# Decoder block on eight cores: the first loads reordered and cut, the past tokens' features in a part of their own, three warming products instead of six

**Trace summary.** The page is one execution under the profiler, slowest core; times in us unless marked ns, Lnnn a source line. Parts: engine busy times, 40 slices in busy tenths (PEclk is TensorE's granted clock), DMA queues, the critical chain, the costliest instruction groups (busy, mean ns, idle before and its releaser), DMA issues.

```text
span 410.2 us, 5849 instructions; the slowest of 8 cores (408.2 to 410.2 us)
## 1 busy us (share of the span) xinstructions
PE 398.4 (97%) x2291; PEld 331.9 (81%) x2291; DVE 316.9 (77%) x457; ACT 269.0 (66%) x364; POOL 0.8 (0%) x6
## 2 busy tenths in 40 slices
PE   7999999999999999989999999999999999999994
PEld 3888888987777777767799897989988788888883
DVE  1699767378987848798865689874469999999985
ACT  3694713265745495867794658885567877788772
POOL 0000000000000000000000000000000000000000
PEclk9999999999999999999999999999999999999998
DMA  8987360079972935755669998999448999999931
GB/s 185 335 294 280 102 209 2 2 201 316 342 270 103 307 104 201 210 205 206 207 223 298 336 344 304 296 276 333 141 177 297 300 336 330 332 353 344 347 123 51
DMA packets 16011, 98.64 MB, mean 240 GB/s; under 512 B 2288, under 2 KB 2544, under 8 KB 5104
## 3 DMA queue, kind: packets, MB, share of 16 engines
q1 hardware_dynamic: 15552, 97.55, 71.5%
q10 hardware_dynamic: 432, 0.73, 0.7%
HBM read 97.74 MB, written 0.52 MB: 240 GB/s over the span
## 4 chain that ended last, share of the span: by engine, by line
PE 82%; DVE 10%; DMA 5%; ACT 1%; issue 1%; SPq 0%; DVEq 0%; ACTq 0%
PE bank L1157 22%; PE bank L1159 22%; PE bank L1158 21%; DVE w_lo L720 6%; DMA raw<-in_weights 5%; PE bank L1145 5%; PE bank L1431 2%; PE bank L1432 2%; PE bank L1433 2%; PE bank L1357 1%; PE bank L1384 1%; PE bank L1531 1%; PE bank L1511 1%; ACT w_hi L363 1%; PE bank L1296 1%
## 5 line engine op out<-in xcount | busy, mean ns | idle before, releaser
L720 DVE TENSOR_TENSOR w_lo<-raw,w_hi 128x1024 fp32r<-128x1024 f32 x168 | 196.7, 1220 | 40.8 <-ACT w_hi L363 39.5
L363 ACT ACTIVATE w_hi<-raw 128x1024 fp32r<-128x1024 f32 x168 | 167.8, 1054 | 38.8 <-PE bank L1159 20.9
L1157 PE MATMUL bank<-w_hi,own_hi 128*128 128x512 f32 x208 | 83.9, 403 | 1.6 <-DVE w_lo L720 0.9
L1159 PE MATMUL bank<-w_hi,own_lo 128*128 128x512 f32 x208 | 81.3, 391 | 0.0
L1158 PE MATMUL bank<-w_lo,own_hi 128*128 128x512 f32 x208 | 81.2, 390 | 0.0
L1157 PEld LDWEIGHTS bank<-w_hi,own_hi 128*128 128x128 f32 x208 | 39.1, 188 | 11.6 <-DVE gates L974 1.7
L1159 PEld LDWEIGHTS bank<-w_hi,own_lo 128*128 128x128 f32 x208 | 39.0, 188 | 8.5
L1158 PEld LDWEIGHTS bank<-w_lo,own_hi 128*128 128x128 f32 x208 | 39.2, 188 | 7.2
L1157 PE MATMUL bank<-w_hi,act_hi 128*128 128x512 f32 (+1 forms) x120 | 43.1, 359 | 0.2 <-DVE w_lo L714 0.2
L1159 PE MATMUL bank<-w_hi,act_lo 128*128 128x512 f32 (+1 forms) x120 | 42.5, 354 | 0.0
L1158 PE MATMUL bank<-w_lo,act_hi 128*128 128x512 f32 (+1 forms) x120 | 42.4, 354 | 0.0
(11 more groups left out here) (192 smaller groups left out, 596.5 us busy)
## 6 DMA issues: line engine op xcount, KB each, us to landing
raw<-in_weights SPq DMA_DIRECT2D x84, 1024.0 KB, 8.8
x_feat<-in_x_turned SPq DMA_DIRECT2D x8, 384.0 KB, 11.9
gates<-in_gate_bias SPq DMA_DIRECT2D x1, 1024.0 KB, 9.6
raw<-in_weights SPq DMA_DIRECT2D x1, 768.0 KB, 9.4
gain<-in_g_mem SPq DMA_DIRECT2D x1, 512.0 KB, 15.7
gain<-in_g_cross SPq DMA_DIRECT2D x1, 512.0 KB, 15.8
mem_tile<-in_mem SPq DMA_DIRECT2D x1, 512.0 KB, 12.1
xn<-in_mem SPq DMA_DIRECT2D x1, 512.0 KB, 13.1
```

Source lines behind the costliest of these rows:

```text
L363: act.activation(w_hi_t[c % W_RING][:, cols], raw[RAW_SLOT[c]][:, cols], ACT.Copy).then_inc(w_hi, 1)
L720: dve.tensor_tensor(w_lo_t[c % W_RING][:, cols], raw[RAW_SLOT[c]][:, cols], w_hi_t[c % W_RING][:, cols].bitcast(F32), ALU.subtract).then_i ...
L1157: pe.matmul(dst, hi, whi, start=first, stop=False)
L1159: return pe.matmul(dst, lo, whi, start=False, stop=last)
```

**Old kernel.**

| before | value |
|---|---|
| times of the kernel, two runs | 432.4 and 412.52 us, median 422.46 us |
| profiled execution | 412.0 us, span of its slowest core 410.2 us |
| PE busy | 398.4 us, 97% |
| DVE busy | 316.9 us, 77% |
| ACT busy | 269.0 us, 66% |
| DMA | 98.64 MB, mean 240 GB/s |
| ACT, near part of a block, 128x640 | 0.82 us each |
| ACT and DVE, past part of a block, 128x128 | 0.39 and 0.35 us each |
| ACT, half a chunk of weights, 128x1024 | 1.05 us each |
| DVE, half a chunk of weights, 128x1024 | 1.22 us each |
| granted TensorE clock, 0 to 60 us | 1.00 of 2.4 GHz |

**Computes.**

```python
def rmsnorm(x, g):
    xf = x.astype(jnp.float32)
    y = xf * lax.rsqrt(jnp.mean(xf * xf, axis=-1, keepdims=True) + EPS)
    return (y * g.astype(jnp.float32)).astype(x.dtype)

def mixer_sublayer(x, positions, g_mix, w_in, b_gate, sink, w_branch_a, w_branch_b, w_out):
    h = rmsnorm(x, g_mix)
    proj = jnp.einsum('bsd,de->bse', h, w_in)
    # split of proj into q/k/v of three dilation groups, q/k/v of a window attention, gates
    ...
    return x + jnp.einsum('bsd,de->bse', merged, w_out)

def reference(...):
        x = mixer_sublayer(...)
        x = cross_sublayer(...)     # attention to 256 memory tokens
        x = mlp_sublayer(...)       # x + relu(h @ w_1)^2 @ w_2
    return rmsnorm(x, g_final)
```

**Patch.** The first step of `V1` gets what it needs in three transfers: the weight piece (256 KB), the first three token tiles of feature block 0 (192 KB), the other two tiles (128 KB, not needed until tile 3). The rest of chunk 0 comes in two transfers, before and after feature block 1. The feature blocks are loaded without the past tokens; these come in one transfer after block 7, and their gain, split and squares are done once for all blocks (VectorE multiplies, ScalarE rounds, VectorE subtracts, ScalarE squares, VectorE sums over the blocks). TensorE's sums of squares wait for that (`past_sum`). Warming products: three instead of six, and the two behind the first weights are gone.

```diff
-WARM, WARM_COLS = 6, 448
-FILL, FILL_COLS = 2, 288
-FIRST_TURNS = 6
+WARM, WARM_COLS = 3, 448
+FIRST_TURNS, FIRST_TILES = 6, 3
...
             def load_features(k):
-                sy.dma_start(x_feat[k][:, :], x_turned[k * P:k * P + P, :]).then_inc(xf_in[k], 16)
+                sy.dma_start(x_feat[k][:, :], x_turned[k * P:k * P + P, 0:NEAR_TOKENS]).then_inc(xf_in[k], 16)
...
-            load_features(0)
-            load(raw[0][:, 0:NCOL], weights[0][:, 0:NCOL], first_in)
+            split = FIRST_TILES * P
+            load(raw[0][:, FIRST_PARTS[0]], weights[0][:, FIRST_PARTS[0]], first_in)
+            load(x_feat[0][:, 0:split], x_turned[0:P, 0:split], xf_in[0])
+            load(x_feat[0][:, split:], x_turned[0:P, split:NEAR_TOKENS], xf_rest_in)
+            load(raw[0][:, FIRST_PARTS[1]], weights[0][:, FIRST_PARTS[1]], second_in)
             load_features(1)
-            load(raw[0][:, NCOL:CW], weights[0][:, NCOL:CW], raw_in[0])
+            load(raw[0][:, FIRST_PARTS[2]], weights[0][:, FIRST_PARTS[2]], raw_in[0])
             load_features(2)
             load_features(3)
             load_chunk(1)
             for k in range(4, KD):
                 load_features(k)
+            load(past_raw[:, :, :], x_turned.rearrange("(k p) t -> p k t", p=P)[:, :, NEAR_TOKENS:], past_in)
             load_chunk(2)
...
+            first_hi_part(0)
             act.wait_ge(mix_in, 16)
-            features_hi(0, NEAR_PART)
-            first_hi_part(0)
-            features_hi(0, PAST_PART)
+            features_hi(0, slice(0, FIRST_TILES * P))
+            features_hi(0, slice(FIRST_TILES * P, NEAR_TOKENS), xf_rest_in)
+            first_hi_part(1)
             features_hi(1)
-            first_hi_part(1)
             first_hi_part(2)
...
             for k in range(4, KD):
                 features_square(k)
+            act.wait_ge(past_mul, 1)
+            act.activation(past_hi[:, :, :], past_gain[:, :, :], ACT.Copy).then_inc(past_hi_out, 1)
+            act.activation(past_raw[:, :, :], past_raw[:, :, :], ACT.Square).then_inc(past_sq, 1)
             split_hi(2)
             root(G_X)
...
+            act.wait_ge(past_split, 1)
             for t in range(NEAR):
                 value_out(v1[:, t, :], bank[t][:, :], t, V1 + 1, t + 1 if t < NEAR - 1 else None)
...
             for k in range(3, KD):
                 add_squares(k)
+            dve.wait_ge(past_in, 16)
+            dve.tensor_tensor(past_gain[:, :, :], past_raw[:, :, :], g_col[:, :].unsqueeze(2).broadcast_to([P, KD, P]), ALU.mult)\
+                .then_inc(past_mul, 1)
+            dve.wait_ge(past_hi_out, 1)
+            dve.tensor_tensor(past_lo[:, :, :], past_gain[:, :, :], past_hi[:, :, :].bitcast(F32), ALU.subtract)\
+                .then_inc(past_split, 1)
+            dve.wait_ge(past_sq, 1)
+            dve.tensor_reduce(x_sq[:, NEAR_TOKENS:], past_raw[:, :, :].rearrange("p k c -> p c k"), AX_X, ALU.add)\
+                .then_inc(past_sum, 1)
             split_lo(2)
             rsqrt(G_X)
...
-            pe.wait_ge(first_in, 16)
-            for n in range(FILL):
-                pe.matmul(bank[7][:, 0:FILL_COLS], zeros[:, 0:P], zeros[:, P:P + FILL_COLS], start=True, stop=True)
-
...
             for k in range(FIRST_TURNS):
-                pe.wait_ge(xf_lo, 2 * k + 1)
+                pe.wait_ge(xf_lo, k + 2 if k else 1)
                 pe.wait_ge(*((w_lo_v, 1), (first_lo, 1), (w_lo_v, 2), (w_lo_v, 2), (w_lo_v, 3), (w_lo_v, 3))[k])
                 for t in range(NEAR):
+                    if k == 0 and t == FIRST_TILES:
+                        pe.wait_ge(xf_lo, 2)
                     ins = near_step(k, t)
...
                 if t == 1:
 
                     pe.wait_ge(sq_added, KD - 1)
+                    pe.wait_ge(past_sum, 1)
                     for i in range(TILES):
```

More of the change, by code:

```diff
@@ L206, in hybrid_block @@
             "region_near", 2 * NEAR * NCOL, [("k1T", F32, 4, NEAR_TOKENS), ("v1", F32, NEAR, NCOL)],
-            [("kx", F32, KD, MEM), ("vx", F32, 2, D)], [(f"x_feat{k}", F32, NEAR_TOKENS + P) for k in range(4, KD)])
+            [("kx", F32, KD, MEM), ("vx", F32, 2, D)], [(f"x_feat{k}", F32, NEAR_TOKENS) for k in range(4, KD)]
+            + [("past_raw", F32, KD, P), ("past_gain", F32, KD, P)])
+        x_feat_near, (past_raw, past_gain) = x_feat_near[:4], x_feat_near[4:]
         (ksT, vs), (qxT,) = overlay(
@@ L212, in hybrid_block @@
             [("xp", F32, XH, MEM), ("xpT", F32, 2 * XH, P)],
-            [("relu", F32, 2, NCOL), ("hid", F32, 2, NCOL)], [(f"x_feat{i}", F32, NEAR_TOKENS + P) for i in range(4)],
+            [("relu", F32, 2, NCOL), ("hid", F32, 2, NCOL)], [(f"x_feat{i}", F32, NEAR_TOKENS) for i in range(4)],
             [("ang", F32, TILES, 32), ("turns_", F32, TILES, 32)])
@@ L221, in hybrid_block @@
         raw_in = [sem(f"raw_in{s}") for s in range(RAW_SLOTS)]
-        first_in, first_hi, first_lo = sem("first_in"), sem("first_hi"), sem("first_lo")
-        xf_in = [sem(f"xf_in{k}") for k in range(KD)]
+        first_in, second_in, first_hi, first_lo = sem("first_in"), sem("second_in"), sem("first_hi"), sem("first_lo")
+        xf_in, xf_rest_in = [sem(f"xf_in{k}") for k in range(KD)], sem("xf_rest_in")
+        past_in, past_mul, past_hi_out, past_split = sem("past_in"), sem("past_mul"), sem("past_hi_out"), sem("past_split")
+        past_sq, past_sum = sem("past_sq"), sem("past_sum")
         const_in, mix_in, mask_in, rope_in, mem_in, res_in, bias_in = (
@@ L351, in first_hi_part @@
             def first_hi_part(b):
-                act.wait_ge(first_in if b == 0 else raw_in[0], 16)
+                act.wait_ge((first_in, second_in, raw_in[0])[b], 16)
                 act.activation(w_hi_t[0][:, FIRST_PARTS[b]], raw[0][:, FIRST_PARTS[b]], ACT.Copy)\
@@ L382, in _, with features_hi @@
             load(g_col[:, :], g_mix, mix_in)
[L384 to L389, removed]
+            def features_hi(k, cols=slice(0, NEAR_TOKENS), arrived=None):
+                act.wait_ge(xf_in[k] if arrived is None else arrived, 16)
+                act.activation(act_hi[:, k, cols], x_feat[k][:, cols], ACT.Copy, scale=g_col[:, k:k + 1]).then_inc(xf_hi, 1)
             def features_square(k):
-                act.wait_ge(xf_lo, 2 * k + 2)
+                act.wait_ge(xf_lo, k + 2)
                 act.activation(x_feat[k][:, :], x_feat[k][:, :], ACT.Square).then_inc(xf_sq, 1)
@@ L437, in _ @@
             split_hi(V1 + 3)
-            act.wait_ge(xf_lo, 2 * KD)
+            act.wait_ge(xf_lo, KD + 1)
             act.activation(own_hi[:, :, :], act_hi[:, :, P::RES].bitcast(F32), ACT.Copy).then_inc(own_ready, 1)
@@ L771, in turned_low_k, with features_lo @@
                 turned_low(name, lo[:, k0:k0 + 4, cols], hi[:, k0:k0 + 4, cols])
[L773 to L780, removed]
+            def features_lo(turn, k, cols=slice(0, NEAR_TOKENS)):
+                dve.wait_ge(xf_hi, turn + 1)
+                dve.scalar_tensor_tensor(out=act_lo[:, k, cols], in0=x_feat[k][:, cols], scalar=g_col[:, k:k + 1],
+                                         in1=act_hi[:, k, cols].bitcast(F32), op0=ALU.mult, op1=ALU.subtract).then_inc(xf_lo, 1)
             def add_squares(k):
@@ L785, in add_squares @@
                     dve.wait_ge(sq_added, k - 1)
-                dve.tensor_tensor(x_sq[:, :], (x_feat[0] if k == 1 else x_sq)[:, :], x_feat[k][:, :], ALU.add)\
+                dve.tensor_tensor(x_sq[:, 0:NEAR_TOKENS], (x_feat[0] if k == 1 else x_sq)[:, 0:NEAR_TOKENS], x_feat[k][:, :], ALU.add)\
                     .then_inc(sq_added, 1)
+            first_lo_part(0)
             dve.wait_ge(mix_in, 16)
[L790 to L793, removed]
+            features_lo(0, 0, slice(0, FIRST_TILES * P))
+            features_lo(1, 0, slice(FIRST_TILES * P, NEAR_TOKENS))
             first_lo_part(1)
+            features_lo(2, 1)
             first_lo_part(2)
-            features_lo(2)
-            features_lo(3)
+            features_lo(3, 2)
+            features_lo(4, 3)
             split_lo(1)
-            features_lo(4)
-            features_lo(5)
-            features_lo(6)
+            features_lo(5, 4)
+            features_lo(6, 5)
+            features_lo(7, 6)
             add_squares(1)
             add_squares(2)
-            features_lo(7)
+            features_lo(8, 7)
             for k in range(3, KD):
                 add_squares(k)
+            dve.wait_ge(past_in, 16)
[7 more added lines that the diff above has]
+                .then_inc(past_sum, 1)
             split_lo(2)
@@ L811, in _ @@
             dve.wait_ge(rope_in, 32)
-            dve.wait_ge(xf_lo, 2 * KD)
+            dve.wait_ge(xf_lo, KD + 1)
             dve.wait_ge(xf_sq, KD)
@@ L1198, in _ @@
                     ins.then_inc(w_used, 1)
-            pe.wait_ge(xf_lo, 2 * KD - 1)
+            pe.wait_ge(xf_lo, KD + 1)
             chunk_ready(V1 + 1)
@@ L1313, in _ @@
             rope_free = lambda name: (rope_mul, ROPE[name] + 1)
```

(1 more changed line is left out.)

**Forecast.** The first weight transfer, landing at 8.52 us, bounds the kernel at the start. TensorE gains 2.1 us, waits 3.3 us at the sums, and later work shifts 1.2 us: 413.2 us against 412.0 us, range 409.8 to 416.0 us.

**Effect.** The edit cost 1.3% of the run time.

| | before | after |
|---|---|---|
| median of the comparison | 413.14 us (10 runs) | 418.17 us (11 runs) |
| ratio after to before, 95% interval | | 1.0131 (1.0115 to 1.0148) |
| profiled execution, span of its slowest core | 410.2 us | 416.4 us |
| spans of the eight cores | 408.2 to 410.2 us | 409.2 to 416.4 us |
| first real product, eight cores | 9.4 to 10.0 us | 7.3 to 8.9 us |

The account below looks back on a forecast made before the run.

Parts of the forecast that it names:

- The serial chain behind the near squares: Past tokens on VectorE and ScalarE: gain 1.2 us, rounding and squaring 2.1 us, sum over blocks 1.2 us; sums start about 34.6 us.
- Everything later shifts by this one microsecond.: All work behind the sums of squares moves by their 1.2 us later start; a few tenths may be taken up.
- The fall of the clock: TensorE's clock falls in the idle stretch between three warming products and the first real one; part of the 417 us case.
- the 3.3 us of waiting: TensorE reaches the sums of squares at about 31.3 us, waits 3.3 us, and gives back the 2.1 us gained.
- 417 us: Slower case: clock falls between warming and first real product, and the strided sum over the blocks takes 3 us.
- The early start: First product needs 448 KB, not 640 KB: landing about 6.2 us, split about 1.7 us, start near 7.9 us, 2.1 us earlier.
- That the start moves the end: TensorE hardly stops after its first real product at 10.04 us, so moving this start moves the end, barring a new wait.

**Why the prediction was wrong.**

It forecast no change, 413.2 us with a range up to 416.0 us; the kernel takes 418.17 us. The main cause of the loss is the past tokens' chain in front of the sums of squares: alone, with the old loads and the old warming, it makes the kernel take 1.0117 times as long, of 1.0131 for the whole change; with the chain moved behind the sums, the past squares left out and six warming products the ratio is 0.9996. About half of what the chain costs is the late start of the sums, and about half the lower clock that TensorE has afterwards (0.50 of 2.4 GHz granted, below called half clock; products of 512 columns then follow each other at 0.43 us in place of 0.23 us).

- **The serial chain behind the near squares** was predicted, in its place and with four pieces: gain, rounding, squaring, sum over the blocks. Gain and rounding measured 1.22 and 1.06 us, as priced. Behind the rounding it was not ScalarE's squaring (1.04 us) that the sum waited for, but VectorE's subtraction beside it (1.22 us), which comes to nearly the same. The sum over the blocks was priced at 1.2 us from a subtraction with as many elements, and took 1.91 us. The sums were put at 34.6 us and began at 35.32 us on the slowest core, and as late as 36.96 us on another.
- **The step that failed: "Everything later shifts by this one microsecond."** The forecast had the sums start 1.2 us late and took this for the whole loss. The sums began 1.9 us late on the slowest core, but the last stage began and ended 6.2 us late (ScalarE's last operation at 412.65 us, before at 406.47 us). The 4.3 us between the two are products at half clock between 35 and 44 us: the sums took 3.14 us in place of 1.77 us, and the fourteen products behind them about 2.9 us longer than at 0.23 us each. The fall of the clock was named as a danger, but for the idle time after warming; the 3.3 us of waiting that the forecast itself put in front of the sums was priced as waiting only, and the clock's fall behind it at nothing. With that wait partly filled by products on zeros, old start and past chain kept, the mean excess of the cores over the kernel before fell from 4.4 to 2.3 us.
- The forecast also named 417 us, close to what came, but for another case: half clock between the warming and the first product, and a sum over the blocks of 3 us. That sum took 1.9 us, and the slowest core kept its clock through the start. That the number is near is luck.
- **The early start** was put at 7.9 us, 2.1 us early, for all cores. It was 7.3 to 8.9 us, and on seven of the eight cores products followed each other at 0.43 us for some 2 to 5.5 us of the start: three warming products end at 5.4 to 6.3 us, and the first real product began 1.0 to 3.3 us later. TensorE was to come to the sums at 31.3 us. It came at 30.9 us on the slowest core and at 33.4 to 35.2 us on the others. With the past chain moved away and its squares left out, the new start alone made the kernel slower, 1.0058; with six warming products in addition it was as fast as before, 0.9996.
- **That the start moves the end**, the other premise, holds on some cores only. In that last kernel four cores ended at about 407 us, some 2 us under before, and four at 410 to 411 us, since feature block 1 landed at 11.9 us there and the second step waited. The metric takes the slowest core, so bringing the first 448 KB forward only moved the wait to the next transfer.
- The past sum doesn't hang on the first transfer, but on the one of weight chunk 1, which ScalarE splits in front of the last feature blocks. On each core the sum was complete 18.6 to 18.7 us after that split could begin, and it could begin at 14.8 to 18.2 us, against 16.4 to 17.7 us before. Where it came first (three cores, past sum at 33.5 to 34.3 us) TensorE, which came at 33.9 to 35.2 us, didn't wait, kept its clock and ended at 409.2 to 410.4 us. This is also why six warming products in the changed kernel won nothing (1.0134): an earlier TensorE just waits longer, 2.0 to 4.5 us on seven cores, where with three it was 1.4 to 4.4 us on five.

The Trainium skill, TensorE: Matmul & The Clock Gate, section on what's actually happening, states that the clock has two rates set by how busy the engine has been recently. The granted clock of this case agrees: it is 0.50 or 1.00 of 2.4 GHz for many microseconds on end, and it fell behind waits of 1.4 to 4.4 us in the changed kernel.

**What to carry to other kernels.**

A new wait on TensorE can cost its length and then the lower clock behind it: price both, even for a wait of 1.7 us as here. Every such wait here had fourteen one-column products behind it; what they add was not tried by itself. Before small parts of many instructions are gathered into one late serial chain, look at which engine already arrived just in time at the place where the chain ends; before the change the squares and TensorE arrived together on the slowest core, and the many small past parts held nobody up. When the first transfer is cut to begin earlier, look at the second step's transfer too, on every core, since the metric takes the one that got its data last.

**What the runs showed of the hardware.**

- The clock fell behind short waits. With the past chain alone and the old start it went to 0.50 on all eight cores, behind 1.7 to 3.0 us of idle time and the fourteen one-column products, and the products of 512 columns then followed each other at 0.43 us for 2.5 to 5 us before they were back at 0.23 us. With zeros multiplied in the wait it fell on one core of eight, with 0.24 us of idle time ahead of the sums; why on that one stays open.
- The granted clock of the records can be wrong at the start. On core 5 of the changed kernel it reads 1.00 from 8 to 12 us, but the products follow each other at 0.43 us, the pace of half clock:

```profile
7.88 0.63 PE L1172 MATMUL bank<-w_lo,act_hi 128*128 128x512 f32 x1
8.30 0.63 PE L1173 MATMUL bank<-w_hi,act_lo 128*128 128x512 f32 x1
8.73 0.63 PE L1171 MATMUL bank<-w_hi,act_hi 128*128 128x512 f32 x1
```

  The Trainium skill, TensorE: Matmul & The Clock Gate, section Seeing it yourself, warns that such records were seen to be unreliable; this case agrees, and the distance of the products is the surer reading.
- A sum over eight blocks read with a stride of 128 elements took 1.91 us on VectorE for 128x1024 elements; an elementwise operation on as many took 1.22 us. The Trainium skill, VectorE: DVE Perf Modes, section on the perf-mode tier table, lists `tensor_reduce` and `tensor_tensor` on fp32 at the same 1x rate. By that rule the sum would take about as long as the subtraction; the measurement decides, and it is 0.7 us longer. Whether the stride does it was not tried.
- Landing times of the first transfers differ between cores of one execution: the first weight piece was there at 5.1 to 6.8 us in the changed kernel, and at 5.0 to 7.6 us in the same kernel with the past chain moved behind the sums.
